# Another order of loads, conversions and products in the opening of the first feed-forward block

### What is the reference?

```python
def swiglu(h, w_gate, w_up, w_down):
    return (jax.nn.silu(h @ w_gate) * (h @ w_up)) @ w_down

    h = jnp.concatenate([meta, x], axis=1)          # 272 tokens
    for l in range(DEPTH):                          # DEPTH = 2
        f = swiglu(rms_norm(h, ffn1_pre[l]), ffn1_wg[l], ffn1_wu[l], ffn1_wd[l])
        h = h + FFN_RESID * rms_norm(f, ffn1_post[l])
        a = rms_norm(h, mix_pre[l])
        ...                                         # pool, short conv and gated linear attention
        h = h + rms_norm(mix, mix_post[l])
        f = swiglu(rms_norm(h, ffn2_pre[l]), ffn2_wg[l], ffn2_wu[l], ffn2_wd[l])
        h = h + FFN_RESID * rms_norm(f, ffn2_post[l])
    return h[:, N_META:]
```

### Which lines change?

SyncE issues the loads of the other parameter rows and of the constants after all gate and up units of the first block, not between its second and third unit; the rows land in `sq_odd` instead of the arena. The meta tokens have a semaphore, a bank (3) and a copy of their own; the tiles of x are transposed into banks 4 to 7 in two halves of four, the second half after the first products. The first unit's first half is split in two parts (gate, up), each with its own load semaphore. The products of the first pair run in the order of high weights ahead of low weights for each half. On ScalarE the third unit's split stands ahead of the load of the Sqrt table, and the fourth unit's split behind the root and the copy of `r_pre`. `spread_pre` stands ahead of the last channel tile of the products with `x_lo`. The transpose of the other rows, their copy and the scaling of `w_glow` move into the down products of the first block. The dummy products at the start are four instead of six, with two more behind the meta tiles and two more behind the first half of x.

```diff
@@ -54,7 +54,7 @@
 LOG_DECAY_MIN = -50.0
 MIX_UNITS = 14
 TAU = 16.0
-WARM_START, WARM_BOUNDARY = 6, 3
+WARM_START, WARM_BOUNDARY = 4, 3
 
 C_QK = 1024
 C_GLOW = 2048
@@ -182,7 +182,7 @@
         laid[0] = 0
         x_tok = place("x_tok", [P, 2, D])
         meta_tok = place("meta_tok", [NMETA, D])
-        par_rows = place("par_rows", [P, P])
+        par_rows = sq_odd[:, 0, 0:P]
 
         laid[0] = 0
         q = place("q", [P, 2, T])
@@ -375,14 +379,14 @@
 
                 wg, wu, _ = weights(phases[0])
                 dst = raw[:, 0].rearrange("p (s k n) -> p s k n", s=2, k=4)
-                sp.dma_start(meta_tok[:, :], meta).then_inc(x_in[0], 16)
+                sp.dma_start(meta_tok[:, :], meta).then_inc(meta_in, 16)
                 for half in range(2):
                     cols, ks = slice(half * 512, half * 512 + 512), slice(2 * half, 2 * half + 2)
                     for tt in range(2):
                         sp.dma_start(x_tok[:, tt, cols], x[0, tt * P:(tt + 1) * P, cols]).then_inc(x_in[half], 16)
                     if half:
                         sp.dma_start(dst[:, 0, ks], wg[:, ks, 0:256]).then_inc(raw_in[0], 16)
-                    sp.dma_start(dst[:, 1, ks], wu[:, ks, 0:256]).then_inc(raw_in[0] if half else first_in, 16)
+                    sp.dma_start(dst[:, 1, ks], wu[:, ks, 0:256]).then_inc(raw_in[0] if half else first_up_in, 16)
 
             def other_rows():
 
@@ -418,12 +422,12 @@
                             first_unit()
                         else:
                             up_unit(j, u0 + j + 1, slice(0, 256))
-                        if j == 1 and u0 == 0:
-                            other_rows()
-                            constant_loads()
                     with sp.Fori(0, GROUPS // 2) as i:
                         for j in range(4):
                             up_unit(2 + j, i * 4 + (u0 + 2 + j + 1), bass.ds(i * 512 + 256 + 256 * (j // 2), 256))
+                    if u0 == 0:
+                        other_rows()
+                        constant_loads()
                     if ph["b"] == NB - 1:
                         for half in range(2):
                             k0, cols = 0, slice(half * 512, half * 512 + 512)
@@ -527,39 +531,45 @@
                 act.activation(x_hi[:, kk, :], h[:, kk, :], ACT.Copy, scale=col("ffn1_pre", 0, kk)).then_inc(xh_ready, 1)
 
 
-            def first_high(half):
-                tiles = lambda w: w[:, 0].rearrange("p (s n) -> p s n", s=2)[:, :, 512 * half:512 * half + 512]
-                if half:
-                    act.wait_ge(raw_in[0], 32)
-                else:
-                    act.wait_ge(first_in, 32)
-                act.activation(tiles(w_hi), tiles(raw), ACT.Copy).then_inc(unit_hi if half else first_hi, 1)
-
-            first_high(0)
+            def first_high():
+                tiles = lambda w: w[:, 0].rearrange("p (s n) -> p s n", s=2)[:, :, 512:1024]
+                act.wait_ge(raw_in[0], 32)
+                act.activation(tiles(w_hi), tiles(raw), ACT.Copy).then_inc(unit_hi, 1)
+
+            def first_part(s_, arrived):
+                act.wait_ge(arrived, 16)
+                act.activation(w_hi[:, 0, 1024 * s_:1024 * s_ + 512], raw[:, 0, 1024 * s_:1024 * s_ + 512], ACT.Copy)\
+                   .then_inc(first_hi, 1)
+            first_part(0, first_in)
+            first_part(1, first_up_in)
             act.wait_ge(par_ready, 1)
-            for kk in range(4):
-                high_x(kk)
-            first_high(1)
+            high_x(0)
+            high_x(1)
+            first_high()
+            high_x(2)
+            high_x(3)
+            high_unit(1, UNIT)
             for kk in range(4, KT):
                 high_x(kk)
-            high_unit(1, UNIT)
             for kk in range(KT):
                 act.activation(f[:, kk, :], h[:, kk, :], ACT.Square).then_inc(sq_ready, 1)
+            high_unit(2, UNIT)
             act.wait_ge(eps_set, 1)
             load_table(ACT.Sqrt)
             for ph in phases:
                 u0, layer, bnd, t0 = ph["u0"], ph["layer"], ph["b"], ph["t_in"]
                 if bnd:
                     split_h(bnd, {"ffn1": "ffn1_pre", "mix": "mix_pre", "ffn2": "ffn2_pre"}[ph["kind"]], layer, t0)
-                else:
-                    high_unit(u0 + 2, UNIT)
                 w4 = (T - t0) // 4
                 act.wait_ge(ss_pre, bnd + 1)
                 act.activation(mean4[:, 0:w4], ps[:, 4, 0:w4], ACT.Sqrt, bias=eps[:, :],
                                scale=1.0 / D).then_inc(pre_root, 1)
-                high_unit(u0 + 3, UNIT)
+                if bnd:
+                    high_unit(u0 + 3, UNIT)
                 act.wait_ge(pre_bc, bnd + 1)
                 act.activation(quarters(r_pre, t0), spread(t0, 1), ACT.Copy).then_inc(r_pre_out, 1)
+                if bnd == 0:
+                    high_unit(3, UNIT)
                 if ph["kind"] != "mix":
                     fi = ph["f"]
 
@@ -838,7 +848,7 @@
             def other_parameters():
 
                 v_.wait_ge(ends_tr, 1 + KT + 1)
-                c = mark(v_.tensor_copy(par[:, n_first:n_rows], ps[:, 6, T + n_first:T + n_rows]))
+                c = mark(v_.tensor_copy(par[:, n_first:n_rows], ps[:, 2, n_first:n_rows]))
                 v_.wait_ge(dve, c)
                 for name in ("ffn1_post", "ffn2_post"):
                     cs = slice(C[name][0], C[name][0] + DEPTH * KT)
@@ -854,35 +864,44 @@
             v_.sem_inc(up_evac, 1)
             v_.sem_inc(up_evac, 1)
 
-            def first_low(half):
-                tiles = lambda w: w[:, 0].rearrange("p (s n) -> p s n", s=2)[:, :, 512 * half:512 * half + 512]
-                if half:
-                    v_.wait_ge(unit_hi, 1)
-                else:
-                    v_.wait_ge(first_hi, 1)
-                v_.tensor_tensor(tiles(w_lo), tiles(raw), f32(tiles(w_hi)), ALU.subtract)\
-                  .then_inc(unit_lo if half else first_lo, 1)
+            def first_low():
+                tiles = lambda w: w[:, 0].rearrange("p (s n) -> p s n", s=2)[:, :, 512:1024]
+                v_.wait_ge(unit_hi, 1)
+                v_.tensor_tensor(tiles(w_lo), tiles(raw), f32(tiles(w_hi)), ALU.subtract).then_inc(unit_lo, 1)
+
+            def first_part(s_):
+                part_ = slice(1024 * s_, 1024 * s_ + 512)
+                v_.wait_ge(first_hi, s_ + 1)
+                v_.tensor_tensor(w_lo[:, 0, part_], raw[:, 0, part_], f32(w_hi[:, 0, part_]), ALU.subtract)\
+                  .then_inc(first_lo, 1)
             v_.wait_ge(ends_tr, 1)
-            v_.tensor_copy(par[:, 0:n_first], ps[:, 7, T:T + n_first]).then_inc(par_ready, 1)
+            v_.tensor_copy(par[:, 0:n_first], ps[:, 2, 0:n_first]).then_inc(par_ready, 1)
+            v_.wait_ge(meta_tr, 1)
+            v_.tensor_copy(h[:, :, 0:NMETA], ps[:, 3, 0:KT * NMETA].rearrange("p (k t) -> p k t", k=KT)).then_inc(meta_h, 1)
 
             def low_x(kk):
                 v_.wait_ge(xh_ready, kk + 1)
                 v_.scalar_tensor_tensor(x_lo[:, kk, :], h[:, kk, :], col("ffn1_pre", 0, kk),
                                         f32(x_hi[:, kk, :]), ALU.mult, ALU.subtract).then_inc(xl_ready, 1)
-            for kk in range(KT):
+            def first_h(kk):
                 v_.wait_ge(ends_tr, kk + 2)
-                v_.tensor_copy(h[:, kk, :], ps[:, kk, 0:T]).then_inc(h_ready, 1)
-                if kk == 3:
-                    first_low(0)
-            first_low(1)
+                v_.tensor_copy(h[:, kk, NMETA:T], ps[:, 4 + kk % 4, 0:2 * P]).then_inc(h_ready, 1)
+            first_h(0)
+            first_h(1)
+            first_part(0)
+            first_part(1)
+            first_h(2)
+            first_h(3)
+            first_low()
             for kk in range(4):
                 low_x(kk)
+            for kk in range(4, KT):
+                first_h(kk)
             low_unit(1, UNIT)
             for kk in range(4, KT):
                 low_x(kk)
-            other_parameters()
+            low_unit(2, UNIT)
             invert(pre_root, 1, pre_inv, 0)
-            low_unit(2, UNIT)
             POST = {"ffn1": "ffn1_post", "mix": "mix_post", "ffn2": "ffn2_post"}
             PRE = {"ffn1": "ffn1_pre", "mix": "mix_pre", "ffn2": "ffn2_pre"}
             for ph in phases:
@@ -910,12 +929,6 @@
                         for g in (1, 2):
                             group(g % 2, u0 + 2 * g + RING, i * 4, i * 2 + (GROUPS * fi + g + 1))
                     d0 = u0 + UP_UNITS
-                    if bnd == 0:
-                        v_.wait_ge(glow_in, 16 * DEPTH)
-                        c0 = C["mix_pre"][0]
-                        v_.tensor_tensor(w_glow[:, :, :], w_glow[:, :, :],
-                                         par[:, c0:c0 + DEPTH * KT].unsqueeze(2).to_broadcast([P, DEPTH * KT, NMETA]),
-                                         ALU.mult).then_inc(glow_ready, 1)
                     if bnd == NB - 1:
                         last_rows(u0)
```

(99 more changed lines are left out.)

### Where does the old version spend its time?

One profiled execution on the slowest core, in us unless ns is written; L12 is line 12 of the kernel. 1 busy time (PEld: TensorE's weight loads), 2 busy tenths in 40 slices (PEclk: granted clock), 3 DMA queues, 4 the chain that ended last, 5 costly groups with the idle time before them and its releaser, 6 DMA issues.

```text
span 1042.4 us, 21511 instructions
## 1 busy us (share of the span) xinstructions
PE 1029.1 (99%) x9090; PEld 993.7 (95%) x9090; DVE 596.3 (57%) x578; ACT 490.1 (47%) x540; POOL 249.5 (24%) x158
## 2 busy tenths in 40 slices
PE   8999999999999999999999999999999999999997
PEld 7999999989999999999989999999899989999886
DVE  5644554378966654454376545533789666555452
ACT  6534443456545633444455443434565555443331
POOL 0333330102501333330103333301034013433300
PEclk9999999999999999999999999999999999999999
DMA  9956436635326555435736553356453357555521
GB/s 273 284 168 189 131 111 197 213 122 163 123 84 200 182 182 170 157 111 175 232 125 205 186 174 126 124 188 212 120 161 124 111 172 226 177 186 191 196 92 40
DMA packets 162322, 172.11 MB, mean 165 GB/s; under 512 B 8620, under 2 KB 149192, under 8 KB 162264
## 3 DMA queue, kind: packets, MB, share of 16 engines
q1 hardware_dynamic: 161816, 170.92, 51.7%
q10 hardware_dynamic: 448, 0.34, 0.1%
HBM read 170.18 MB, written 1.05 MB: 164 GB/s over the span
## 4 chain that ended last, share of the span: by engine, by line
PE 96%; SPq 1%; DMA 1%; DVE 1%; ACT 0%; issue 0%; DVEq 0%
PE ps L1224 24%; PE ps L1226 24%; PE ps L1225 24%; PE ps L1256 2%; PE ps L1241 2%; PE ps L1257 2%; PE ps L1339 2%; PE ps L1356 2%; PE ps L1401 2%; PE ps L1399 2%; PE ps L1400 2%; PE ps L1357 2%; PE ps L1540 1%; PE ps L1283 1%; PE ps L1428 1%; DMA raw<-in_ffn_wu 1%
## 5 line engine op out<-in xcount | busy, mean ns | idle before, releaser
L746 DVE TENSOR_TENSOR w_lo<-raw,w_hi 128x2048 fp32r<-128x2048 f32 (+3 forms) x175 | 382.9, 2191 | 301.2 <-ACT w_hi L494 300.8
L1224 PE MATMUL ps<-x_hi,w_hi 128*128 128x272 f32 (+1 forms) x1568 | 451.2, 288 | 1.9 <-ACT r_pre L562 1.9
L1225 PE MATMUL ps<-x_lo,w_hi 128*128 128x272 f32 (+1 forms) x1568 | 450.3, 287 | 0.0
L1226 PE MATMUL ps<-x_hi,w_lo 128*128 128x272 f32 (+1 forms) x1568 | 450.0, 287 | 0.0
L494 ACT ACTIVATE w_hi<-raw 128x2048 fp32r<-128x2048 f32 (+3 forms) x175 | 313.0, 1791 | 216.4 <-PE ps L1226 159.5
L1224 PEld LDWEIGHTS ps<-x_hi,w_hi 128*128 128x128 f32 x1568 | 296.1, 189 | 3.7 <-issue 2.9
L1225 PEld LDWEIGHTS ps<-x_lo,w_hi 128*128 128x128 f32 x1568 | 295.9, 189 | 0.1
L1226 PEld LDWEIGHTS ps<-x_hi,w_lo 128*128 128x128 f32 x1568 | 295.5, 188 | 0.0
L1144 POOL TENSOR_TENSOR up<-gate,up 128x544 f32<-128x544 f32 (+1 forms) x44 | 59.4, 1351 | 379.1 <-ACT gate L572 379.1
L1147 POOL TENSOR_TENSOR hid_lo<-up,hid_hi 128x544 f32 (+3 forms) x44 | 122.8, 2791 | 46.0 <-ACT hid_hi L576 46.0
L572 ACT ACTIVATE gate<-gate 128x544 f32<-128x544 f32 (+1 forms) x44 | 28.7, 653 | 199.3 <-DVE gate L902 199.3
(11 more groups left out here) (197 smaller groups left out, 1087.0 us busy)
## 6 DMA issues: line engine op xcount, KB each, us to landing
raw<-in_ffn_wg SPq DMA_DIRECT2D x87, 512.0 KB, 4.0
raw<-in_ffn_wu SPq DMA_DIRECT2D x87, 512.0 KB, 5.0
raw<-in_ffn_wd SPq DMA_DIRECT2D x72, 384.0 KB, 3.2
raw<-in_w_in SPq DMA_DIRECT2D x40, 512.0 KB, 4.5
raw<-in_ffn_wd SPq DMA_DIRECT2D x20, 512.0 KB, 4.8
raw<-in_w_out SPq DMA_DIRECT2D x16, 512.0 KB, 4.7
raw<-in_ffn_wd SPq DMA_DIRECT2D x28, 256.0 KB, 3.3
x_tok<-in_x SPq DMA_DIRECT2D x4, 256.0 KB, 4.6
```

Of the source, the lines that this page charges most:

```text
L746: v_.tensor_tensor(w_lo[:, slot, 0:n], raw[:, slot, 0:n], f32(w_hi[:, slot, 0:n]), ALU.subtract)\
L1224: pe.matmul(out_, wh, xh, start=first, stop=False)
L1225: pe.matmul(out_, wh, xl, start=False, stop=False)
L1226: return pe.matmul(out_, wl, xh, start=False, stop=last)
```

### What were the times without the change?

| what | before |
|---|---|
| median of 3 runs (range) | 1043.32 us (1043.20 to 1045.29) |
| the profiled execution: time, span | 1044.4 us, 1042.4 us |
| TensorE busy | 1029.1 us of the span (99%) |
| VectorE busy | 596.3 us (57%) |
| ScalarE busy | 490.1 us (47%) |
| GpSimd busy | 249.5 us (24%) |
| mean granted TensorE clock | 0.998 of full speed |
| transfers | 172.11 MB, 165 GB/s over the span |

### What did the forecast say?

TensorE was taken to set the end nearly everywhere, carrying opening losses through unchanged. A loop 2.6 us earlier plus 1.2 us counted for the clock gave 3.8 us: 1039.5 us predicted, range 1037.8 to 1041.8 us.

### Faster or slower?

| | before | after |
|---|---|---|
| median of 8 runs (range) | 1044.40 us (1043.20 to 1045.73) | 1041.96 us (1041.13 to 1042.67) |
| profiled execution, span | 1042.4 us | 1040.3 us |
| TensorE busy | 1029.1 us | 1029.0 us |
| loop over the other gate and up units begins | 27.46 us | 25.53 us |
| from there to the end of the span | 1014.9 us | 1014.8 us |

A forecast was written before the change was run, and what follows sets the result against it.

The forecast's parts named there:

- The drop of TensorE's clock behind the idling: Fifteen slow matmuls from 28.18 to 31.57 us before; shorter idling might keep the clock up, returning 1.5 us, counted as 1.2.
- The loop's start: Loop over the other gate and up units: forecast to begin near 24.9 us instead of 27.46, 2.6 us earlier.
- the way to the inverse: Opening: root waits for the Sqrt table (about 22.4 us), then inverse for the third unit's low weights (about 23.7).
- The idling: TensorE ahead of its spread in the opening: forecast to idle some 0.9 us, waiting for the inverse.
- The third and fourth units: Loads in the opening: forecast to be issued some 9 us earlier.
- the earlier loop: Opening: root and copy ahead of the fourth split, earlier loads, products about 2 us earlier; together 2.6 us.
- The rows and constants behind the up units: Loads moved to the end of the up units, where loads run far ahead: no visible cost expected.
- the forecast gain of 3.8 us: Whole kernel: 2.6 us from the loop's earlier start plus 1.2 us counted for the clock.

### Why was the prediction right in direction and too high in size?

The main cause of the measured outcome, from the profiled executions: the loop over the other gate and up units begins 1.93 us earlier (25.53 us against 27.46), because the copy of `r_pre` no longer waits for a fourth unit that is loaded late and split first. The drop of TensorE's clock behind the idling, on whose going 1.2 us were counted, came again: behind the remaining 1.18 us of idling fifteen matmuls start about 0.226 us apart, against 0.125 us beside them. All ten traces together ("after" with what was altered in it), by the length of the longest idling of TensorE between 20 us and the loop:

| kernel | idling, us | clock behind it | loop begins, us | from there to the end, us |
|---|---|---|---|---|
| after, dummies ahead of the inverse | none | held | 27.20 | 1013.5 |
| after, six at the start and those dummies | none | held | 26.10 | 1013.5 |
| after, six at the start, second time | 0.21 | held | 25.31 | 1013.3 |
| after, six at the start | 0.41 | held | 24.80 | 1013.3 |
| after, second time | 0.76 | held | 24.90 | 1013.5 |
| before, copy ahead of the fourth split | 0.92 | held | 26.23 | 1013.2 |
| after, fourth split ahead of the copy | 1.16 | fell | 25.35 | 1014.8 |
| after | 1.18 | fell | 25.53 | 1014.8 |
| before | 1.94 | fell | 27.46 | 1014.9 |
| after, loads put back | 2.50 | fell | 28.99 | 1015.4 |

The last column is the span less the loop's start. It is 1013.2 to 1013.5 us where the clock held and 1014.8 us or more where it fell, so the drop costs 1.3 us or more, and what else differs behind the loop's start is within about 0.3 us. Each row is one execution, and no run altered the idling alone: in the two kernels with dummies ahead of the inverse TensorE would have had nothing to idle for anyway. That the length of the idling decides whether the clock falls fits all ten rows, but it is not shown by itself.

- The loop's start was forecast near 24.9 us and came at 25.53 in the trace of after, 24.90 in its second trace. What was mis-sized is the way to the inverse, forecast at 23.7 us: it ran from 23.64 to 24.21, so either its own 0.57 us was left out or the way to its end was counted too short. About 0.3 us of the 0.63 missing is the landing of the second unit, split at 13.47 us in after, 13.17 before and 12.83 in the second trace, as ScalarE's chain of splits, x tiles and squares hangs on that. From that split to the end of the inverse it took 10.74 us and 10.76 us in the two traces, where the forecast left 10.5. The idling was 1.18 us, not 0.9. The third and fourth units were issued 8.7 and 7.0 us earlier, where 9 were forecast for both; nothing waited for them.
- The step that failed is "if the shorter idling keeps the clock up, 1.5 us more come back; I count 1.2". The size of the drop was right (1.3 us between the two traces of the kernel after, 1.5 us by the slow matmuls), the share of executions that would be free of it was not: with an idling of 0.76 us the unchanged kernel held the clock, with 1.18 us it lost it. The idling is what is left between TensorE's products and the inverse, so both the landing of the loads and TensorE's own pace set it. Of 12 timed spans of it on one chip three were at 1038.1 to 1038.5 us, one of them traced and free of the drop, and nine at 1039.6 or more; an estimate from that share is a count of 0.4 us. The kernel before, too, had executions without the drop, going by their mean clock (1.0 in 8 of 23 on one chip, at spans of 1039.9 to 1041.1 us against 1041.9 and more for the slower half, and in 4 of 33 and 0 of 12 on two others; a mean of 0.999 tells nothing, as the clock also falls in the last 2 to 4 us of a span, behind TensorE's last work), so part of that gain could be in its median already.
- The four dummy products at the start instead of six have no term in the forecast. They cost something: with six the kernel took 1040.73 us where with four it took 1042.03 us on the same chip (ratios to before 0.9973 and 0.9988). In one trace with four dummy products (with more dummies further on) the four dummy matmuls behind the meta tiles took 2.18 us instead of 1.18, TensorE stayed at the lower rate until about 10 us, and the first products came at 11.04 us instead of 8.98. None of the five traces that start with six shows this; two of the five that start with four do, neither of them a trace of the unchanged kernel after. How many executions of after were late in this way is not seen, as only two were traced. The late rise is one way to the loss; another is the idling: in the two traces with six (without dummies further on) TensorE idled 0.41 and 0.21 us ahead of the spread, and the clock held. In the second of them the loads were as late as in a trace that idled 1.16 us and lost the clock (second unit split at 13.24 us in both), and TensorE's last products with low weights came 0.97 us later. How the 1.3 us divide between the two is open.
- The forecast gave the earlier loop to the new order, the early loads and the earlier products together. The order alone gives 1.23 of the 1.93 us, and the same median within the intervals. With only the copy put ahead of the fourth unit's split, and the loads left late, the kernel before took 1042.22 us, ratio 0.9982; with all of the change but the copy still behind that split, 1042.02 us, ratio 0.9979. Each removes the wait for `r_pre` and leaves another: 0.92 us for the third unit's low weights in the first, 1.16 us for the inverse in the second. The first gains by the clock what it lacks at the loop's start (26.23 us, no drop in its trace). The early loads without the rest of the change were not timed. With the loads put back in the kernel after it took 1045.91 us, ratio 1.0017, since there the root also waits for the third unit's split.
- The rows and constants behind the up units cost nothing above 0.3 us, as forecast: they are issued from 106.5 to 114.1 us, and the time from the loop's start to the end is 1014.8 us with them there and 1014.9 us without, both with the drop; without it, 1013.3 to 1013.5 us and 1013.2 us.
- The range ended at 1041.8 us and the median was 1041.96. It was set from a first median of before of 1043.32 us, while eight runs gave 1044.40; against those the forecast gain of 3.8 us would stand at 1040.6. So of the 2.5 us between forecast and median 1.1 us come from a first median that was low by chance and 1.4 us are missing gain. In the profiled executions, which gained 2.1 us, 1.7 us are missing: 0.6 at the loop's start and 1.0 at the clock. Late starts may add to it by an amount that no run isolates.

The Trainium skill, TensorE: Matmul & The Clock Gate, section "What's actually happening", says that the rate takes one of two levels only and that the number of slow matmuls at a kernel's start differs from run to run of the same kernel. The traces agree: 0.226 us or 0.125 us between starts, and in two traces of the same kernel, the one with six dummy products at the start, the first twelve matmuls took 4.50 us and 5.24 us. The section "Wait — 56ns, not 53.3ns?" gives the distance as the columns over the rate, plus 2.5 ns at the upper level; an estimate from it for 272 columns is 227 ns and 116 ns, where the rows show 226 ns and 125 ns: they agree at the lower level and differ at the upper, where the measurement decides.

### What carries over to other kernels?

An idling that is shortened but not removed may still bring the clock down: read behind the new wait whether the matmuls are further apart, and count the recovery of the clock only by the share of executions that show it. Dummy products at the start alter when everything behind them runs, so two of them fewer (1.3 us here) is a change to be timed by itself. When a change pulls several levers at one wait, try each alone: here the order of two steps alone, a change of one place, gave as much as the whole within the intervals. A filler ahead of a wait is tested only in an execution that would have waited, so look when the awaited work was ready.

### What did the runs show of the hardware?

Two traces of the same kernel have spans 1.9 us apart (1040.3 and 1038.4 us): 1.3 us because TensorE's rate falls once, for fifteen matmuls at 0.226 us, and 0.6 us at the loop's start. They differ in when a 1 MB unit is there to be split, 13.47 or 12.83 us, and in the idling that follows from it; that this is what parts the other executions too is an inference. The slow matmuls need not begin at the idling's end: in after they begin 2.1 us behind the start of the spread that ended it (24.27 to 26.38 us), in before 0.7 us behind the wait's end (27.46 to 28.18 us). At the start the view by windows lists a granted clock of 1.00 throughout, although the eight first matmuls took 3.96 us and four later ones 1.18 us, that is 0.49 and less than 0.3 us each: at the start the rate has to be read from the matmuls' distances. Dummy products ahead of a wait only delay what follows when the wait would have been short: in the two traces with them the inverse was ready 0.2 and 0.55 us before the first dummy began, and the spread had to wait for their 1.0 us.
